# The last layer's late rows summed by TensorE in PSUM, ahead of the final norm

**Profile.** The page is one execution under the profiler, slowest core; times in us unless marked ns, Lnnn a source line. Parts: engine busy times, 40 slices in busy tenths (PEclk is TensorE's granted clock), DMA queues, the critical chain, the costliest instruction groups (busy, mean ns, idle before and its releaser), DMA issues.

```text
span 1213.3 us, 14771 instructions
## 1 busy us (share of the span) xinstructions
PE 1050.4 (87%) x5340; PEld 612.9 (51%) x5340; DVE 539.6 (44%) x1137; ACT 292.1 (24%) x641; POOL 286.4 (24%) x286
## 2 busy tenths in 40 slices
PE   5999999999998988877785989999998988977870
PEld 5677777775446333333334767754556333323320
DVE  4655655654347111111126798995456111011117
ACT  3123232233111111011113555555111101111003
POOL 3100000001002311111043598970003112011044
PEclk9999999999999998999997999999999999999896
DMA  9933322234806999999995292100028999999995
GB/s 278 364 122 115 114 88 87 87 130 163 325 35 253 366 419 421 418 420 420 420 357 168 69 389 62 35 26 1 35 89 311 405 420 418 400 419 421 421 368 187
DMA packets 109547, 304.81 MB, mean 251 GB/s; under 512 B 17359, under 2 KB 64591, under 8 KB 85782
## 3 DMA queue, kind: packets, MB, share of 16 engines
q1 hardware_dynamic: 87814, 253.95, 54.4%
q0 software_dynamic: 21520, 49.88, 11.2%
q10 hardware_dynamic: 160, 0.26, 0.1%
HBM read 274.94 MB, written 57.38 MB: 274 GB/s over the span
## 4 chain that ended last, share of the span: by engine, by line
PE 61%; DMA 20%; DVE 8%; issue 4%; POOL 3%; ACT 3%; SPq 1%; POOLq 0%; DVEq 0%; ACTq 0%
PE bank L1353 13%; DMA arena<-in_w_up 13%; PE bank L584 9%; PE bank L480 8%; PE bank L1372 6%; PE bank L1683 5%; PE bank L623 4%; DMA ring<-in_w_up 4%; POOL ring L1857 3%; PE bank L645 2%; PE bank L686 2%; PE bank L661 2%; PE bank L1342 2%; DMA work<-in_w_pw 2%; PE bank L388 1%
## 5 line engine op out<-in xcount | busy, mean ns | idle before, releaser
L1353 PE MATMUL bank<-ring,work 128*64 128x512 f32 x704 | 167.9, 632 | 32.1 <-DMA ring<-in_w_up 30.3
L1372 PE MATMUL bank<-ring,work 128*64 128x512 f32 x512 | 121.4, 617 | 32.2 <-DVE work L1391 21.6
L1387 DVE TENSOR_TENSOR work<-work,bank 128x256 f32<-128x256 f32 x32 | 13.5, 421 | 271.5 <-ACT work L1383 271.5
L1683 PE MATMUL bank<-arena,work 128*128 128x256 f32 (+1 forms) x512 | 128.7, 415 | 6.0 <-DMA work<-in_w_pw 4.8
L1353 PEld LDWEIGHTS bank<-ring,work 128*64 128x64 f32 x704 | 58.8, 145 | 138.7 <-issue 136.4
L1683 PEld LDWEIGHTS bank<-arena,work 128*128 128x128 f32 x512 | 99.2, 194 | 34.8 <-issue 7.8
L1857 POOL TENSOR_TENSOR ring<-ring 128x576 f32<-128x576 f32 x76 | 107.2, 1410 | 41.0 <-ACT ring L1802 31.6
L480 PE MATMUL bank<-ring,arena 128*128 128x512 f32 x224 | 100.8, 604 | 2.6 <-ACT arena L1841 2.6
L1903 DVE SCALAR_TENSOR_TENSOR bank<-work,ring,bank 128x576 f32<-128x576 f32 x129 | 94.8, 816 | 0.0
L1353 PE MATMUL bank<-arena,work 128*64 128x512 f32 x320 | 75.0, 623 | 12.0 <-DMA arena<-in_w_up 12.0
L1372 PEld LDWEIGHTS bank<-ring,work 128*64 128x64 f32 x512 | 35.9, 141 | 95.3 <-issue 68.3
(11 more groups left out here) (291 smaller groups left out, 1506.5 us busy)
## 6 DMA issues: line engine op xcount, KB each, us to landing
ring<-in_w_down SPq DMA_DIRECT2D x32, 2048.0 KB, 23.4
ring<-in_w_gate SPq DMA_DIRECT2D x20, 2048.0 KB, 22.0
ring<-in_w_up SPq DMA_DIRECT2D x20, 2048.0 KB, 27.3
arena<-in_w_gate SPq DMA_DIRECT2D x10, 2048.0 KB, 18.4
arena<-in_w_up SPq DMA_DIRECT2D x8, 2048.0 KB, 25.2
ring<-in_w_qkv SPq DMA_DIRECT2D x24, 512.0 KB, 6.0
y_sorted<-gain POOLq DMA_DIRECT2D x8, 1536.0 KB, 5.7
work<-in_w_pw SPq DMA_DIRECT2D x16, 512.0 KB, 5.1
```

The costliest lines, as they stand in the source:

```text
L1353: mm = nc.tensor.matmul(bank[2 + s][rr, :], rows_t[:, c, rr], wgu[g][:, :, e, c, :], start=c == 0, stop=c == C - 1)
L1372: mm = nc.tensor.matmul(bank[5 + h][rr, :], hts[:, c, rr], wdn[s][:, e, c, h * HALF:(h + 1) * HALF], start=c == 0, stop=c == FC - 1)
L1683: mm = nc.tensor.matmul(bank[banks[h][w]][:, 0:end - at], wp[s][:, w, c, :], xt[:, c, at:end], start=c == 0, stop=c == C - 1)
```

**Starting point.**

| what | us |
|---|---|
| median of 3 runs | 1217.77 (1213.48 to 1218.26) |
| profiled execution, its own time | 1215.14 |
| its span in the trace | 1213.3 |
| TensorE busy in the span | 1050.4 (87%) |
| VectorE busy in the span | 539.6 (44%) |
| last 27.3 us (1186.0 to 1213.3): TensorE busy | 0 |
| last 27.3 us: VectorE busy | 21.87 |
| last 13.3 us: granted clock of TensorE (1 is full speed) | 0.50 |

**Reference program.**

```python
for layer in range(DEPTH):
    ...                      # attention in layer 0, convolution in layer 1
    xp = xp + hier_moe(rms_norm(xp, norm_ffn[layer]), ...)   # top-2 of 32 experts per row
    xs = xs + hier_moe(rms_norm(xs, norm_ffn[layer]), ...)
y_prompt = rms_norm(xp, norm_final)
y_sample = rms_norm(xs, norm_final)
```

**Patch.** In the last layer VectorE makes, ahead of each tile's early adds, a matrix with the late gates on the diagonal. TensorE sums the tile in two PSUM banks: the identity times `x` (after the early adds), then the diagonal matrix times the late rows. Squares and norm products of the final norm read the banks; the late adds of VectorE fall away in that layer. Filler products stand between the first tiles' sums. The fifth tile uses the banks of the first one again and waits until the first tile's norm is done.

```diff
+        SUM_BANKS = (0, 4, 6, 2, 0)
+        late_diag = [work[0:rows[j], j * P:j * P + rows[j]] for j in range(TILES)]
+        def to_norm(n, j):
+            if n < 2 * LAYERS:
+                return x[0:rows[j], j, :]
+            b = SUM_BANKS[j]
+            return psum[0:rows[j], b:b + 2, :].rearrange("p b k -> p (b k)")
...
-            steps.done(nc.scalar.activation(out, x[0:r, j, :], ACT.Square, accum_out=ss[0:r, 0, j:j + 1]))
+            steps.done(nc.scalar.activation(out, to_norm(n, j), ACT.Square, accum_out=ss[0:r, 0, j:j + 1]))
...
-            nc.vector.scalar_tensor_tensor(out, x[0:r, j, :], ss[0:r, 2, j:j + 1], gain[0:r, 0, :], ALU.mult,
+            nc.vector.scalar_tensor_tensor(out, to_norm(n, j), ss[0:r, 2, j:j + 1], gain[0:r, 0, :], ALU.mult,
...
-                if n > 0 and j < TILES:
+                if 0 < n < 2 * LAYERS and j < TILES:
                     combine_dve(dve, steps, n // 2 - 1, j)
...
         def early_dve(dve, steps, l, j):
             r = rows[j]
+            if l == LAYERS - 1:
+                steps.done(nc.vector.tensor_scalar(late_diag[j], ident[0:r, 0:r], late_gate[0:r, 0, j:j + 1], None, ALU.mult))
...
+        def last_sums_pe(pe):
+            l = LAYERS - 1
+            def halves_of(j):
+                return [(bank[SUM_BANKS[j] + h][0:rows[j], :], slice(h * HALF, (h + 1) * HALF)) for h in range(2)]
+            def kept(j):
+                r = rows[j]
+                pe.wait_ge(early_sum, TILES * l + j + 1)
+                for out, cols in halves_of(j):
+                    nc.tensor.matmul(out, ident[0:r, 0:r], x[0:r, j, cols], start=True, stop=False)
+            def late(j):
+                pe.wait_ge(late_in[j], 16 * (l + 1))
+                for out, cols in halves_of(j):
+                    mm = nc.tensor.matmul(out, late_diag[j], y_late[j][0:rows[j], cols], start=False, stop=True)
+                mm.then_inc(combined, 1)
+            pe.wait_ge(base.y_ev_a, EPAIRS * LAYERS + FREE)
+            pe.wait_ge(base.y_ev_d, EPAIRS * LAYERS + FREE)
+            for j, count in ((0, 0), (1, 8), (2, 7), (3, 18)):
+                keep_running(count)
+                kept(j)
+            for j in range(TILES - 1):
+                late(j)
+            pe.wait_ge(normed, TILES * 2 * LAYERS + 1)
+            kept(TILES - 1)
+            late(TILES - 1)
...
                 experts_pe(pe, l)
+            last_sums_pe(pe)
```

**Effect.** Change in run time: +0.43%.

| | before | after |
|---|---|---|
| median of 22 runs each, us | 1217.47 (1210.68 to 1219.91) | 1219.68 (1216.2 to 1226.66) |
| ratio to before, 95% interval | | 1.0043 (1.0029 to 1.0057) |
| profiled execution, its own time / span, us | 1215.14 / 1213.3 | 1217.88 / 1215.9 |
| last expert product ends, us in the trace | 1184.82 | 1183.47 |
| last norm ends, us in the trace | 1209.96 | 1212.58 |

What follows compares the result with a forecast made beforehand. VectorE bounds the end until 1209.96 us; changed, TensorE's chain from 1185.95 us (products 18, fillers 7.4) ends near 1211.5, plus 2.98 gives a last norm near 1214.5, 4.5 us later. Forecast 1222 us, 1216 to 1227.

Steps and rivals of the forecast that it cites:

- What set the end: Kernel end: VectorE's adds and norm products set the time until 1209.96 us, late adds about 6.4; the change moves it to TensorE.
- The five diagonal products: VectorE, last layer: five matrices with gates on the diagonal, 0.28 us each, mostly fitting its waits for gathered rows.
- The products: TensorE's serial chain after the experts: twenty float products of 512 columns, 0.90 us each, cost 18 us.
- The fillers: TensorE between the tile sums: 33 products of 128 columns cost 7.4 us, at most 9.6.
- The end: Behind TensorE's last tile: square, root, reciprocal and product take 2.98 us, so the last norm ends near 1214.5 us.
- The sum: TensorE's chain from 1185.95 us plus the closing steps: last norm near 1214.5 us, 4.5 us later than before.
- The late rows: Last layer's late gathered rows, issued by 1199.93 us, will no longer be waited for.
- The rival: Fillers hide in unseen waits, the last late rows alone set the end, kernel takes 1216 us; no separate chance given.
- The one step that failed: TensorE at the kernel's end: fillers hold the granted clock up, which was 0.50 in the last 13 us.

**Why the prediction was right.**

The main cause of the measured loss is that the change replaces a VectorE queue by a longer serial chain on TensorE, and 7.4 us of this chain are filler products, of which 4.0 us stand in front of work that was ready. With the block of 18 fillers left out alone the kernel took 1217.4 us (ratio to before 1.0, 0.9978 to 1.0021), and the last norm came 25.09 us behind the last expert product, against 29.11 us with the change and 25.14 us before it. These lengths are of one trace each.

- **What set the end.** The prediction said that VectorE, with its adds and norm products nearly back to back, sets the time in the last 25 us, that the five late adds are 6.4 us of that, and that taking them away moves the path to TensorE. So it came, with one thing left out: in the trace before, VectorE also stood still for 1.27 us until the gathered early rows of the fifth tile landed, and only from there, at 1193.77 us, did its work alone with ScalarE's squares set the end. With the change VectorE waits 7.15 us ahead of the first norm, and the chain that ended last is TensorE without a gap from 1184.69 to 1209.62 us. This is why taking work from the limiting engine gained nothing. The five diagonal products, 1.4 us together, were forecast to fit VectorE's waits mostly, and they did: its early adds end 11.78 us behind the last expert product, where it was 11.54 before the change.
- **The products.** Forecast were 18 us for twenty products, 0.90 us each; they took 17.57 us. A tile's two halves at full pace are 1.72 us, so 0.86 us a product. The Trainium skill, "FP8 and Floating Point Precision", section "TensorE Precision Notes", says that true FP32 takes four passes through the array; four times 512 columns at 2.4 GHz are 0.853 us, as an estimate from it, and the trace agrees.
- **The fillers.** Forecast were 7.4 us for 33, scaled from the 512-column pieces as an estimate; they took 7.36 us.
- **The end.** From TensorE's last product to the last norm were forecast 2.98 us, and it took 2.96 (1209.62 to 1212.58). The sum gave 4.5 us lost; the traces show 3.97. Of the difference, 0.43 us is the products, sized too long, and 0.15 us a rounding: the chain's start at 1185.95 us and the terms of 18 and 7.4 us add up to 1211.35 us, and the prediction went on with 1211.5. The 0.43% of the timing is 5.2 us, between 3.5 and 6.9; both 4.5 and 3.97 lie in that interval.
- **The late rows.** The prediction held that they would no longer be waited for. With the fillers that is so. Without them it is not, and this bounds what leaving them out can bring: without any filler the identity products wait for early sums (0.67 and 0.85 us) and the first late product for its rows (0.27 us), and the products that start behind these three waits take 0.78 us more in all (a tile's pair 1.98 us in place of 1.72, the late products of four tiles 7.13 in place of 6.87). So 7.36 us of fillers give back 4.77.
- **The rival.** The strongest way to the other side was that the fillers hide in waits. For the fifteen ahead of the second and third tile this holds in part: they take 3.34 us, and leaving them out as well brings some 0.75. For the eighteen ahead of the fourth tile it does not: their 4.02 us came back whole when they alone were left out.
- **The one step that failed.** The prediction said that the fillers hold the granted clock up, which had sunk to 0.50 in the kernel before. With the change the clock was up, 1.00 until TensorE's last product; but not by the fillers' doing, for with all of them left out it was 1.00 over the same products. The Trainium skill, "TensorE: Matmul & The Clock Gate", Part 1, says that the clock follows how busy TensorE has been; the trace of before agrees, where it sank to 0.50 once TensorE had stopped, and in the run without fillers it read 1.00 with the products alone, waits of 0.67 and 0.85 us among them. The step was no term of the sum, so the time did not suffer from it.

What the change could be worth without its fillers: 1215.77 us, ratio 0.9986 (0.9968 to 1.0004), which is not clear of no change, the last norm 24.34 us behind the last expert product where it was 25.14. Of the 6.4 us of adds taken from VectorE hardly one microsecond is left, as the late products on TensorE can only start when the first late rows land, 10.6 us behind the last expert product, and from there it is 7.13 us for four tiles, 3.6 for both sums of the fifth, and 2.96 us of square and norm. Whether one more arrangement of these sums would be clearly faster was not tried. That the fifth tile's products are on the path is shown: with this tile back on VectorE and all fillers kept the last norm came 26.93 us behind the last expert product, 2.18 us earlier than with the change; ScalarE's and VectorE's queue took over the rest of the 3.6 us.

**What to carry to other kernels.**

Moving work off the limiting engine pays only if the chain that it becomes elsewhere is shorter: add it up from its first possible start, fillers and all, before counting what is taken away. A filler product is free only where the engine would wait anyway, so put each block against the time when its successor's input is ready; here fifteen fillers ahead of the second and third tile cost some 0.75 of their 3.34 us, and eighteen ahead of the fourth cost all of their 4.02 us. Whether a filler is needed for the clock is read from the granted clock of a run without it.

**What the runs showed of the hardware.**

- The granted clock stayed at 1.00 through idle gaps of TensorE of 0.67 and 0.85 us and a wait of 1.22 us ahead of the first sums, in the run without fillers; in the kernel before, where TensorE did nothing after 1184.8 us, it was 0.72 on average over the next 12.2 us and 0.50 after that.
- A product of 64 rows by 64 columns of weights with 512 columns takes as long as one of 128 by 128: the fifth tile's pairs took 1.86 and 1.73 us where a full tile's took 1.72.
- A square read from PSUM took 1.02 us for 1024 elements a row, where the same from SBUF took 1.04 to 1.06; the norm product took 1.28 us from either. The Trainium skill, "VectorE: DVE Perf Modes", section "Specifications", says that VectorE sits closer to SBUF and ScalarE closer to PSUM; ScalarE agrees by 0.02 to 0.04 us, and for VectorE no difference shows.
